# Weight units loaded as two transfers of 4096-byte rows in place of one of 8192-byte rows, on eight cores

## The chip, the cores and the metric

One Trainium2 chip. The kernel runs on its 8 cores at once, each on 64 of the 512 tokens; no core sends anything to another, and each reads all weights from memory itself. The metric is the device time of the slowest core in microseconds (us), less is better.

## What is computed

One encoder block in float32. A state-space mixer and a sliding-window attention work side by side on the same projection, a gate merges them, and a SwiGLU feed-forward network follows.

```python
h = rms_norm(x, norm1_g)                       # x: 512 tokens x 2048
proj = h @ w_in                                # 2048 x 6400: u, q, k, v, two gates
y_a = s5_mixer(u, ...)                         # scan over the tokens, then z * sigmoid(z @ w_glu)
y_b = sink_window_attention(q, k, v, sinks)    # chunks of 64, window of 128 keys
merged = sigmoid(ga) * (y_a @ w_a) + sigmoid(gb) * (y_b @ w_b)
x = x + merged @ w_o
h2 = rms_norm(x, norm2_g)
x = x + (silu(h2 @ w_gate) * (h2 @ w_up)) @ w_down    # 2048 x 5632, twice, and 5632 x 2048
out = rms_norm(x, normf_g)
```

## The kernel before

**The weights.** All matrices but the one for u are laid out on the host in units: `unit_layout` makes each unit an array of 128 rows by 2048 float32 (1 MiB, contiguous in memory, a row of 8192 bytes for each SBUF partition). A unit holds four tiles of 128 input channels by 512 output columns. `UNITS` lists the 210 units in the order in which TensorE uses them: q (8), k and v (2), g (32), b (8), l (4), a (8), o (16), then gate and up (`w_G` and `w_U`, 44 each, taken in turn), then d (44). `ORDER`, written out by hand, sets the order of the work of all engines.

**The ring.** Units land in 16 to 19 buffers of 8 KB per partition (`ring`, one SBUF tensor for each place of `PLACES`). `PLACE[u]` is the buffer of unit u, `BEFORE[u]` the unit that used it last, and `NTH[u]` how many units used that buffer ahead of u. Each buffer has a semaphore of its own, `raw_here[p]`. A transfer adds 16 to it when it has landed, so unit u is there when the semaphore has reached 16 * (NTH[u] + 1): that is `arrived(u)` (L307 to L309).

**The queue.** SyncE (SP) issues nearly all transfers from one queue, in program order: first x and the weights of u in eight groups (L399 to L412), in rows of 256 to 2048 bytes, then `load(u)` for all units. `load` waits until TensorE is through with the buffer's last unit (`units_done`), issues the transfer (L389), and goes on. For the last 24 units (`CLOSE`) it waits besides until the unit four places ahead has landed (`FLIGHT`, L387), so that no more than four are under way. The last two units are already loaded in halves (L395, L397), and their second halves have semaphores of their own.

**TensorE.** `stream` (L986 to L1007) takes two units at a time, one for each half of the array's output rows. It waits until both have arrived, runs eight matmuls for the pair (L1005, 128x64 by 128x512), and counts `units_done`. Before the units, up to 90 us, it works on u (L984). The other engines turn, scan, gate and normalise between blocks; none of them issues weights of the ring.

```python
raw_here = [sem(f"raw_here{i}") for i in range(len(PLACES))]
...
for u in us:
    pe.wait_ge(*arrived(u))
```

Of the kernel before, what the change touches and what calls it, by code (L numbers as in the profile page):

```python
# [35 lines left out]
UNIT = UK * NB  # L36
# [42 lines left out]
UNITS, INDEX, BLOCK, BEGUN = [], {}, {}, {}  # L79
# [13 lines left out]
def weight_unit(job, i, side):  # L93

    if job == "kv":
        return "k", i
    per, n = DEPTH_OF[job[0]] // UK, int(job[1:])
    if job[0] == "F":
        return "GU"[side], n * per + i
    return job[0], (2 * n + side) * per + i  # L100


def last_unit(job):

    return INDEX[job, DEPTH_OF[job[0]] // UK - 1, 1] + 1
# [14 lines left out]
PLACE, BEFORE, NTH = {}, {}, {}  # L120
# [48 lines left out]
def build(nc, x_t, weights, lam_p, b_p, c_p, vecs_p, sinks_p, ident_p, bias_p, u_s, out_t):  # L169
    with ExitStack() as ctx:  # L170
        base = -(-nc.sbuf_base // 32) * 32

        def at(name, shape, kb, dt=F32):
            off = base + int(kb * 1024)
            assert off + 4 * int(np.prod(shape[1:])) <= nc.sbuf_usable_end, name
            return nc.alloc_sbuf_tensor_at(name, shape, dt, offset=off)

        def sem(name):
            return ctx.enter_context(nc.semaphore(name))


        ring = [at(f"ring{i}", [P, UNIT], kb) for i, kb in enumerate(PLACES)]
# [85 lines left out]
        raw_here = [sem(f"raw_here{i}") for i in range(len(PLACES))]  # L268
# [37 lines left out]

        def arrived(u):  # L307

            return raw_here[PLACE[u]], 16 * (NTH[u] + 1)  # L309

        def turn_read(nb):

# [45 lines left out]
        @block.sync  # L358
        def _(sp):
            def load(u):  # L360
                name, i = weight_unit(*UNITS[u])
                p = PLACE[u]
                if BEFORE[u] is not None:

                    sp.wait_ge(units_done, BEFORE[u] + 1)
                elif u < FIRST and p in (13, 10):

                    sp.wait_ge(k_done, 8 if p == 13 else 12)
                elif u >= FIRST and p == 18:

                    sp.wait_ge(bu_done, HT)
                    sp.wait_ge(past_seen, HT)
                elif u >= FIRST and p in (5, 16):

                    sp.wait_ge(y_done, 2)
                elif u >= FIRST and p == 17:

                    sp.wait_ge(units_done, last_unit("g3"))
                    sp.wait_ge(past_ready, HT)
                    sp.wait_ge(zz_ready, 1)  # L380
                elif u >= FIRST and p == 1:

                    sp.wait_ge(mrg_ready, 2)
                unit = weights[name][i]
                if u >= CLOSE:

                    sp.wait_ge(*arrived(u - FLIGHT))  # L387
                if u < len(UNITS) - 2:
                    sp.dma_start(ring[p][:, :], unit).then_inc(raw_here[p], 16)  # L389
                elif u == len(UNITS) - 1:  # L390

                    before = weights[name][weight_unit(*UNITS[u - 1])[1]]
                    for h in range(2):
                        part = slice(UNIT // 2 * h, UNIT // 2 * h + UNIT // 2)
                        sp.dma_start(ring[PLACE[u - 1]][:, part], before[:, part]  # L395
                                     ).then_inc(last_here[0] if h else raw_here[PLACE[u - 1]], 16)
                        sp.dma_start(ring[p][:, part], unit[:, part]).then_inc(last_here[1] if h else raw_here[p], 16)  # L397

            for g, (k0, n, _, _) in enumerate(GROUPS):  # L399
                if k0 >= 12:  # L400

                    sp.wait_ge(k_done, k0 - 10)
                sp.dma_start(x_raw[g][:, :, TOK:], x_t[:, k0:k0 + n, 0:T - TOK]).then_inc(x_here[g], 16)
                sp.dma_start(x_raw[g][:, :, 0:TOK], x_t[:, k0:k0 + n, T - TOK:]).then_inc(x_here[g], 16)
                w_k = weights["u"][:, :, P * k0:P * (k0 + n)].rearrange("c p n -> p c n")
                if g == 0:
                    sp.dma_start(w_raw[g][:, 0:4, :], w_k[:, 0:4, :]).then_inc(w_here[g], 16)
                    sp.dma_start(w_raw[g][:, 4:8, :], w_k[:, 4:8, :]).then_inc(w_here0, 16)
                else:
                    sp.dma_start(w_raw[g][:, :, :], w_k).then_inc(w_here[g], 16)  # L410
                if g == 2:
                    sp.dma_start(bb[:, 0:2, :, :], b_p).then_inc(b_here, 16)  # L412
            for u in range(len(UNITS)):
                load(u)
            for i in range(2):

                sp.wait_ge(out_ready, i + 1)
                sp.dma_start(out_t[:, 8 * i:8 * i + 8, :], xo[:, 8 * i:8 * i + 8, :]).then_inc(out_st, 16)
            sp.wait_ge(out_st, 32)
# [543 lines left out]
        def _(pe):  # L963
# [22 lines left out]
            def stream(job, i0, i1):  # L986

                nb, kt = BLOCK[job], DEPTH_OF[job[0]]
                if i0 == 0:
                    pe.wait_ge(*fed[job[0]])  # L990
                    if nb >= 2:
                        pe.wait_ge(g_ready, nb - 1)
                    else:
                        pe.wait_ge(u_out, 2 + nb)
                for i in range(i0, i1):
                    us = [INDEX[job, i, e] for e in range(2)]
                    for u in us:
                        pe.wait_ge(*arrived(u))
                    for j in range(UK):
                        k = UK * i + j  # L1000
                        for e, u in enumerate(us):
                            if us[1] == len(UNITS) - 1 and j == UK // 2:
                                pe.wait_ge(last_here[e], 16)
                            rows = slice(64 * e, 64 * e + 64)
                            ins = mm(acc[nb % 2][rows, :], still[job[0]][:, k, :], k_tiles(ring[PLACE[u]], NB)[:, j, :],  # L1005
                                     start=k == 0, stop=k == kt - 1)
                    ins.then_inc(units_done, 2)  # L1007
# [71 lines left out]
            for step in ORDER[1:]:  # L1079
                kind, _, rest = step.partition(" ")  # L1080
                if step == "kv":
# [4 lines left out]
                    for i in range(2):  # L1086
                        pe.wait_ge(*arrived(u + i))
                        w = k_tiles(ring[PLACE[u + i]], P)
                        for k in range(KT):
                            for e in range(2):  # L1090
                                rows, flags = slice(64 * e, 64 * e + 64), dict(start=k == 0, stop=k == KT - 1)
                                if i == 0:
                                    ins = mm(out_[rows, 0:KEYS], w[:, k, rows], xg[:, :, k, :], **flags)
                                else:
                                    ins = mm(out_[rows, KEYS:2 * KEYS], xg[:, e, k, :], w[:, k], **flags)
                        ins.then_inc(units_done, 1)
# [223 lines left out]
```

## Time and profile before

| | us |
|---|---|
| median of 3 runs | 729.12 (727.48 to 755.23) |
| the profiled execution, device time | 725.74 |
| its span on the slowest core (core 5) | 724.0 |
| spans of the eight cores | 718.1 to 724.0 |
| TensorE matmul busy on core 5 | 588.5 (81%) |
| DMA queue of SP: packets | 43648 |
| bytes moved | 236.62 MB, mean 327 GB/s |

The profile is one execution. The span runs from the first to the last instruction on a core; the device time of the same execution is 1.7 us longer than the slowest core's span. A packet is one contiguous piece that one of the core's 16 DMA engines moves (or the four bytes with which it counts the semaphore). "DMA share" is the mean share of time in which these 16 engines had a packet under way. MB and GB/s are decimal.

### The profile page before, as it was taken

The page shows a single profiled execution, that of the slowest core. Times are in us where ns is not written, and L with a number is a line of the kernel's source. Part 1 is how long each engine was busy: PE and PEld are TensorE (multiplying, and loading weights), DVE is VectorE, ACT ScalarE, POOL GpSimd, SP SyncE. Part 2 cuts the span into 40 slices and gives each one's busy share as a digit, 9 for nine tenths or more (in the row PEclk, how much of TensorE's full clock was granted, in tenths as well). Part 3 has the DMA queues.
Part 4 walks back from the last instruction along what each step waited for, and adds up shares of the span by engine and source line. Part 5 has one row for each costly group of instructions (what it writes and reads, how often), then busy time and mean ns, then how long its engine had stood idle before and what let it go on. Part 6 is the DMA issues. An engine that isn't in the chain of part 4 may idle for free.

```text
span 724.0 us, 7353 instructions; the slowest of 8 cores (718.1 to 724.0 us)
## 1 busy us (share of the span) xinstructions
PE 588.5 (81%) x3029; PEld 269.2 (37%) x3029; DVE 200.6 (28%) x421; ACT 107.6 (15%) x196; POOL 22.4 (3%) x35
## 2 busy tenths in 40 slices
PE   8999999999979479999898677767575775676765
PEld 7888856544434222233342222222221221222222
DVE  4997510599999710000100000000000000000002
ACT  5454441143121010001110000000000000001000
POOL 0000002023010000000000000000000000000000
PEclk9999999999988667788889999899999999989999
DMA  8999999999999999999999999999999999999994
GB/s 228 272 296 349 333 311 314 343 344 341 345 326 343 343 333 335 344 341 346 339 334 340 344 346 343 327 341 339 348 339 335 340 342 343 338 320 347 339 313 128
DMA packets 44752, 236.62 MB, mean 327 GB/s; under 512 B 6416, under 2 KB 15760, under 8 KB 17968
## 3 DMA queue, kind: packets, MB, share of 16 engines
q1 hardware_dynamic: 43648, 233.85, 96.1%
q10 hardware_dynamic: 864, 1.72, 0.8%
q0 software_dynamic: 208, 0.59, 0.4%
q8 instruction: 24, 0.39, 0.2%
q14 instruction: 8, 0.07, 0.0%
HBM read 235.56 MB, written 0.52 MB: 326 GB/s over the span
## 4 chain that ended last, share of the span: by engine, by line
DMA 45%; PE 39%; DVE 13%; issue 1%; ACT 1%; SPq 1%; DVEq 0%
DMA ring<-w_U 25%; PE acc L1005 22%; DMA ring<-w_d 19%; PE side L984 6%; DVE tmp L148 3%; PE turn L984 3%; PE acc L984 3%; DVE own L151 2%; DVE own L149 2%; DMA w_raw<-w_u 1%; PE turn L1237 1%; PE side L1155 1%; DVE power L337 1%; DVE b_tmp L338 1%; PE side L1141 1%
## 5 line engine op out<-in xcount | busy, mean ns | idle before, releaser
L1005 PE MATMUL acc<-ring,xg 128*64 128x512 f32 x1024 | 253.9, 644 | 59.5 <-DMA ring<-w_U 59.0
L1005 PEld LDWEIGHTS acc<-ring,xg 128*64 128x64 f32 x1024 | 81.2, 146 | 211.6 <-issue 210.4
L1005 PE MATMUL acc<-ring,m_t 128*64 128x512 f32 x352 | 90.7, 658 | 41.4 <-DMA ring<-w_d 39.9
L1005 PEld LDWEIGHTS acc<-ring,m_t 128*64 128x64 f32 x352 | 30.7, 149 | 99.4 <-issue 96.8
L953 DVE SCALAR_TENSOR_TENSOR s_c<-s_b,turn 128x256 f32<-128x256 f32 x11 | 4.6, 421 | 224.3 <-ACT s_b L644 224.3
L1005 PE MATMUL acc<-ring,mrg 128*64 128x512 f32 x128 | 35.3, 721 | 1.5 <-DVE mrg L943 1.5
L547 ACT ACTIVATE g_sb<-acc,col 128x512 f32<-128x512 f32 x11 | 7.6, 687 | 150.9 <-PE acc L1005 149.3
L699 DVE TENSOR_TENSOR w_low<-w_raw,wk_hi 128x1024 fp32r<-128x1024 f32 x16 | 19.6, 1225 | 18.2 <-ACT wk_hi L497 16.2
L984 PE MATMUL side<-wk_hi,xk_hi 128*128 128x512 f32 x64 | 20.2, 392 | 1.6 <-ACT wk_hi L493 1.3
L1005 PE MATMUL acc<-ring,ya 128*64 128x512 f32 x64 | 19.4, 774 | 2.2 <-DVE ya L935 2.2
L984 PE MATMUL side<-w_low,xk_hi 128*128 128x512 f32 x64 | 20.1, 391 | 0.1
L984 PE MATMUL side<-wk_hi,x_low 128*128 128x512 f32 x64 | 20.0, 389 | 0.0
L1237 PEld LDWEIGHTS turn<-ident,g_sb 128*128 128x128 f32 x96 | 10.6, 146 | 24.4 <-issue 17.5
L1005 PEld LDWEIGHTS acc<-ring,mrg 128*64 128x64 f32 x128 | 10.5, 162 | 24.6 <-issue 22.9
L919 DVE SCALAR_TENSOR_TENSOR g_sb<-acc,resid 128x512 f32<-128x512 f32 x1 | 0.7, 692 | 66.6 <-PE acc L1005 66.6
L1237 PE MATMUL turn<-ident,g_sb 128*128 128x128 f32 x96 | 16.7, 300 | 2.9 <-ACT g_sb L547 2.9
L1005 PE MATMUL acc<-ring,yb 128*64 128x512 f32 x64 | 16.8, 678 | 0.7 <-ACT yb L601 0.7
L898 DVE SCALAR_TENSOR_TENSOR g_sb<-acc,resid 128x256 f32<-128x256 f32 x2 | 0.8, 421 | 58.6 <-PE acc L1005 58.6
L489 ACT ACTIVATE xk_hi<-x_raw,vecs 128x512 fp32r<-128x512 f32 x16 | 11.6, 722 | 36.3 <-PE side L984 36.1
L497 ACT ACTIVATE wk_hi<-w_raw 128x1024 fp32r<-128x1024 f32 x15 | 15.7, 1048 | 3.1 <-DMA w_raw<-w_u 3.1
L547 ACT ACTIVATE g_sb<-acc 128x512 f32<-128x512 f32 x7 | 4.2, 594 | 69.7 <-PE acc L1005 69.7
L148 DVE TENSOR_TENSOR tmp<-tmp,a_dup 128x512 f32<-128x512 f32 (+1 forms) x30 | 14.2, 473 | 0.9
(225 smaller groups left out, 543.6 us busy)
## 6 DMA issues: line engine op xcount, KB each, us to landing
ring<-w_G SPq DMA_DIRECT2D x44, 1024.0 KB, 33.2
ring<-w_U SPq DMA_DIRECT2D x44, 1024.0 KB, 33.6
ring<-w_d SPq DMA_DIRECT2D x42, 1024.0 KB, 13.2
ring<-w_g SPq DMA_DIRECT2D x32, 1024.0 KB, 13.9
ring<-w_o SPq DMA_DIRECT2D x16, 1024.0 KB, 19.7
ring<-w_q SPq DMA_DIRECT2D x8, 1024.0 KB, 19.0
ring<-w_b SPq DMA_DIRECT2D x8, 1024.0 KB, 15.8
ring<-w_a SPq DMA_DIRECT2D x8, 1024.0 KB, 17.4
```

The lines of the kernel that those rows point to most:

```text
L148: mine(v.tensor_tensor(t, prev.unsqueeze(2).to_broadcast(shape), a.unsqueeze(1).to_broadcast(shape), ALU.mult))
L149: mine(v.tensor_tensor(into, cur, t[:, :, 0], ALU.add))
L151: return v.tensor_tensor(by_part, by_part, t[:, :, 1].rearrange("p n (r g) -> p n r g", r=2)[:, :, ::-1, :], ALU.add)
L337: mine.count(v.tensor_tensor(power[:, gs, :, new], power[:, gs, :, old], a_re, ALU.mult))
L338: mine(v.tensor_tensor(t, power[:, gs, :, old], a_im, ALU.mult))
L489: run(xk_hi[k % 2][:, :], x_of(x_raw, k), ACT.Copy, scale=vecs[:, k:k + 1]).then_inc(xhi_ready, 1)
L497: run(w_hi, w_of(w_raw, k), ACT.Copy).then_inc(whi_ready, 1)
L547: run(g_sb[nb % 2][:, :], acc[nb % 2][:, :], ACT.Copy, scale=scale).then_inc(g_ready, 1)
L699: v.tensor_tensor(w_of(w_low, k), w_of(w_raw, k), wk_hi[k % 2][:, :].bitcast(F32).rearrange("p (c n) -> p c n", n=P), ALU.subtract).then_i ...
L984: return mm(u_bank[i][:, :], x, w, start=start, stop=stop)
L1005: ins = mm(acc[nb % 2][rows, :], still[job[0]][:, k, :], k_tiles(ring[PLACE[u]], NB)[:, j, :], start=k == 0, stop=k == kt - 1)
L1237: ins = flip(turned_into[:, i], g_sb[nb % 2][:, P * i:P * i + P], ident[:, :])
```

## The change

Each full unit, 208 of the 210, is loaded by two transfers, one of columns 0 to 1023 and one of columns 1024 to 2047 of all 128 rows. Both add 16 to the buffer's semaphore, so a unit is there when it has grown by 32. The last two units were loaded in halves before, and their loads are as they were; the first half of each counts on `raw_here`, hence 32 for each earlier unit and 16 for this one.

```diff
         def arrived(u):
 
-            return raw_here[PLACE[u]], 16 * (NTH[u] + 1)
+            return raw_here[PLACE[u]], 32 * NTH[u] + (32 if u < len(UNITS) - 2 else 16)
 ...
                 if u < len(UNITS) - 2:
-                    sp.dma_start(ring[p][:, :], unit).then_inc(raw_here[p], 16)
+                    for h in range(2):
+                        part = slice(UNIT // 2 * h, UNIT // 2 * h + UNIT // 2)
+                        sp.dma_start(ring[p][:, part], unit[:, part]).then_inc(raw_here[p], 16)
```

Nothing moves on the compute engines; only the semaphore values that they wait for change. On SP each row becomes two. In the queue of SP near the end of the kernel, where the wait for the unit four places ahead stands (`raw_here0` and so on; `ring_54` and the like are buffers of the ring), there was before:

```order
224 L389 DMA ring_54<-w_d 128x2048 [waits raw_here0,units_done]
225 L389 DMA ring_65<-w_d 128x2048 [waits raw_here2,units_done]
226 L389 DMA ring_55<-w_d 128x2048 [waits raw_here3,units_done]
227 L389 DMA ring_56<-w_d 128x2048 [waits raw_here4,units_done]
228 L389 DMA ring_66<-w_d 128x2048 [waits raw_here5,units_done]
```

and at the same place after the change:

```order
407 L391 DMA ring_54<-w_d 128x1024 [waits raw_here0,units_done]
408 L391 DMA ring_54<-w_d 128x1024
409 L391 DMA ring_65<-w_d 128x1024 [waits raw_here2,units_done]
410 L391 DMA ring_65<-w_d 128x1024
411 L391 DMA ring_55<-w_d 128x1024 [waits raw_here3,units_done]
412 L391 DMA ring_55<-w_d 128x1024
```

The waits stand ahead of the first half of a unit alone; the second half follows at once. The order of the units and of the waits is the same.

## Rows read from the trace of the kernel before

**Rows 1.** The page: the span in 40 slices, clock, DMA share and rate:

```profile
PE   8999999999979479999898677767575775676765
PEclk9999999999988667788889999899999999989999
DMA  8999999999999999999999999999999999999994
GB/s 228 272 296 349 333 311 314 343 344 341 345 326 343 343 333 335 344 341 346 339 334 340 344 346 343 327 341 339 348 339 335 340 342 343 338 320 347 339 313 128
```

**Rows 2.** The page: packets by size (each limit includes the smaller), and SP's queue:

```profile
DMA packets 44752, 236.62 MB, mean 327 GB/s; under 512 B 6416, under 2 KB 15760, under 8 KB 17968
q1 hardware_dynamic: 43648, 233.85, 96.1%
```

**Rows 3.** The chain of waits, core 5, in order of time: start us, us, what:

```profile
375.46 37.12 DMA ring<-w_U
...
702.70 9.65 DMA ring<-w_d
...
712.49 4.38 PE acc L1005 x16
```

**Rows 4.** The waits of TensorE, core 5: total us, times, longest us:

```profile
PE acc L1005 <- DMA ring<-w_U: 59.0, 29, 3.2
PE acc L1005 <- DMA ring<-w_d: 39.9, 20, 3.6
```

**Rows 5.** Windows, core 5: us, PE PEld DVE ACT POOL busy, PEclk, DMA share, GB/s:

```profile
20.00:40.00 20.00, 20.00 (x90) 16.53 (x89) 19.52 (x41) 9.69 (x16) 0.00 (x0) 1.00 0.98 287
400.00:550.00 150.00, 104.39 (x414) 36.87 (x416) 5.05 (x12) 6.43 (x12) 0.00 (x0) 0.92 1.00 341
600.00:650.00 50.00, 32.98 (x126) 11.26 (x124) 0.00 (x0) 0.00 (x0) 0.00 (x0) 0.90 0.99 333
```

**Rows 6.** SP's queue, core 5, us 24:36 and then us 400:550: packets, MB, share:

```profile
q1 hardware_dynamic: 2987, 3.40, 94.3%
...
q1 hardware_dynamic: 7011, 51.06, 99.7%
```

**Rows 7.** Windows, core 3, while the halved units land (columns as in 5):

```profile
704.00:706.00 2.00, 2.00 (x12) 0.74 (x10) 0.00 (x0) 0.00 (x0) 0.00 (x0) 1.00 1.02 412
```

**Rows 8.** Issues of SP at L389, us 400:500, core 5: ns min/median/max:

```profile
L389 SPq DMA_DIRECT2D ring<-w_G x17: 437/2462/3272, 399.9 to 498.2; - x17
L389 SPq DMA_DIRECT2D ring<-w_U x17: 2330/2940/7482, 400.4 to 499.0; - x17
...
DMA to landing us min/median/max: 32.1/33.6/37.6
```

**Rows 9.** The same, core 5, us 610:690:

```profile
L389 SPq DMA_DIRECT2D ring<-w_d x21: 327/328/2876, 608.3 to 689.2; - x21
...
DMA to landing us min/median/max: 11.4/12.2/31.2
```

## The prediction

> **What bounds the kernel now.** I read the slices of the page first, since they tell which resource is full and when. The DMA engines stand at 9 tenths or more from the second slice to the last but one, at 340 GB/s or so, while TensorE falls to 5 to 7 tenths in the second half [rows 1]. The chain of waits says the same in another way: from 375 us on it is made almost wholly of transfers of the ring, the first listed piece 37.12 us long, and the last piece that is not tail is a half of a last unit, which starts at 702.70 and lands 9.65 us later. After it only 4.38 us of matmuls and the last norm are left [rows 3]. TensorE waits 59.0 us for `w_U` and 39.9 us for `w_d`, in 49 short waits of at most 3.6 us [rows 4]: it uses each unit as soon as it lands. The windows give the share by stage: 1.00 at 341 GB/s between 400 and 550 us, 0.99 at 333 in the stretch where SP keeps no more than four units under way [rows 5]. So the end is set by one queue that never runs empty, and what counts is how long the 16 engines take for 208 full units, that is 208 x 1.0486 MB = 218.1 MB, at 341 GB/s 639.6 us. A change of that rate by 1% is 6.4 us at the end, in whichever stage it falls, because the queue is busy in all of them. The clock and every compute wait lie beside it.
>
> **Part 1: more packets.** A full unit has 128 rows, 8 for each engine, and each engine adds one packet of 4 bytes to count the semaphore. Now an engine moves 8 packets and 1; after the change it moves 16 and 2. The page's size classes bear the first half out: 44752 - 17968 = 26784 packets have 8 KB or more, and 208 x 128 = 26624 of them are unit rows [rows 2], so a row is not cut up before it is moved. The change adds 9 packets per unit and engine, 208 x 9 = 1872 on each engine.
>
> What does one more packet cost? Two rows with very different packet sizes give a straight line. Between 400 and 550 us SP's queue had 7011 packets of 51.06 MB in 99.7% of 16 x 150 us, which is 341.3 ns for a mean of 7283 bytes; between 24 and 36 us it had 2987 of 3.40 MB in 94.3% of 16 x 12 us, 60.6 ns for 1138 bytes [rows 6]. The slope is 280.7 ns / 6145 B = 0.0457 ns per byte, and what is left at no bytes is 60.6 - 52.0 = 8.6 ns per packet. If all of that reached the end, the cost would be 1872 x 8.6 ns = 16.1 us, 77 ns on the 3.07 us that a unit takes. That is the upper end.
>
> The lower end of this term is zero, by the late windows of another core [rows 7]. Near 704 us core 3 has nothing left but the last units, which are loaded in halves already, in the very rows of 4096 bytes of the changed kernel, and its 16 engines, at share 1.02, move 412 GB/s. Other cores have finished their loads at about that time. So engines that carry rows of 4096 bytes could move some 400 GB/s, and the 341 of the long stages is what something behind them, shared with other cores, hands out. An engine that spends 9 ns more between rows then waits 9 ns less for its next bytes. The spare room is (412 / 1.02) / 341 = 1.18, against a need of 1.025.
>
> I take a third of the upper end, 5.4 us. The nearest row is the one of 4096-byte rows, which speaks for nothing at all; but it is two microseconds of one core in a quiet moment, and the stretch from 20 to 40 us is 20 us of full load where small rows bring no more than 287 GB/s at a share of 0.98 [rows 5]. There the cost of small packets is not swallowed, so I don't set it at zero.
>
> The Trainium skill, page "DMA: Bandwidth & Descriptors", section "Rules for kernel authors", speaks against the change: for the highest bandwidth it wants 128 partitions and at least 1 MiB per DMA, and the section "Anatomy of one DMA" puts a fixed cost of about 2.0 us beside the bytes on each. By that price, paid one after another, 208 more transfers would add some 416 us; an estimate from that page. The trace disagrees for a full queue: a unit takes 33.6 us from issue to landing and yet one lands every 3.07 us, so fixed parts of eleven transfers lie over each other [rows 8]. The sum by the page's price would be 1140 us, by the rows it is the one below.
>
> **Part 2: SP issues twice as much.** Where SP isn't held, an issue takes 0.33 us [rows 9]; two take 0.66 us for a unit that needs 3.07 us on the engines. In the last 24 units SP waits for a landing first, but three more units, over 9 us of work, are under way then, and the first half still goes out as early as before. Cost 0; if that cover went (one unit under way) each of 24 units would be late by 0.33 us, 8 us. Nobody but the two stores of the output is queued behind them.
>
> **Part 3: the queue's reach.** In the feed-forward stage an issue takes 2.5 to 2.9 us, with some of 7.5 us, instead of 0.33 [rows 8]: SP is held because the queue is full, with 33.6 / 3.07 = 11 units in it. If what is full is counted in packets or transfers, the changed kernel holds 5 to 6 units, and landing takes 17 us from issue. That order is first in, first out, and 17 us still covers the longest issue, so I cost it at 0. Its bound is the stretch with four units under way: 333 in place of 341 GB/s [rows 5], 2.4%, over the 310 us of that stage (290 to 600 us) 7.4 us. If it is counted in bytes, nothing changes.
>
> **Part 4: the count.** A pair of units is there when all four halves are. The second half of the later unit is the last piece in the queue in both kernels, so TensorE is released at the same place. No wait is added, and nothing else moves. Cost 0.
>
> **Part 5: the memory's side.** A half takes 4096 bytes of every 8192 of the unit, and its other half is read a moment later. No row shows this for a long stretch. On the gain side, the best slice of the page has 349 GB/s [rows 1]; if the whole ran at that, 218.1 MB would take 624.9 us, 14.7 less. On the loss side the nearest row is the 287 GB/s of the u weights, which are read in pieces of 512 to 2048 bytes from rows of 8192 [rows 5]. The loss is bounded in part 1 by the same rows. I take 0, between the two.
>
> **The sum.** 725.7 us (the profiled execution, span 724.0) + 5.4 = 731.1 us. The runs without a profile began at 727.5, 1.7 above the profiled one, and their median is 729.1. On that scale I predict 733 us, 0.5% over the median, a difference that a measurement of this kernel can hardly tell from none: about 2%, 14.6 us, is what it can tell.
>
> **The rivals.**
> A, slower: the packet cost reaches the end in full. The mechanism is that each engine is its own bottleneck: the time that it waits for bytes comes on top of each row and doesn't shrink. For it: the straight line [rows 6], in which a busy engine's time has a fixed part of 8.6 ns under full load. Against it: core 3's 412 GB/s, and a long-stage rate that is the same all over the page. Price 16.1 us, so 727.5 + 16.1 = 743.6, rounded 744. It decides at "slower by 2%" only if more than 14.6 / 16.1 = 91% gets through, or if part 3 adds to it (751).
> B, faster: smaller pieces share the memory better, and the rate rises to that of the best slice, 349. Price -14.7 us: 713. For it: the stretches are not equal, so something other than the engines sets them. Against it: no row of the long stages ties rate to piece size, and the small pieces of the start are slower. The Trainium skill gives numbers on this side: on "DMA: Bandwidth & Descriptors", section "iDMA fabric", a stream of 1 MiB DMAs with rows of 4 KiB brings about 702 GB/s for two cores that share a memory stack. By that number, 351 a core, 218.1 MB would take 621 us and the kernel 709; an estimate from that page, and no run here shows it yet.
> C, slower: the pieces with gaps between them are served worse. If a fifth of the way from 341 down to 287 were lost, the rate would be 330 and the cost 21 us: 749. Only the rows of the start speak for it, and they have pieces two to eight times smaller.
> D, the reach alone costs: 7.4 us over the forecast, 740.
> E, the change doesn't do what it says, because the issue merges both halves or rows were cut at 4 KB before. The size classes speak against it [rows 2]; the time would be that of now, 729.
>
> **How the numbers follow.** Forecast (a part of the packet cost, 727 to 738): 0.56. A: 0.15, of which a bit under half passes 2%. B: 0.08, half of it over 2%. C: 0.08. D: 0.08. E: 0.05. Faster by over 2%: 0.05. Slower by over 2%: 0.07 of A, 0.08 of C, 0.02 of D, 0.01 of the forecast, 0.18. Within 2%: 0.77. The range leaves out the far half of B and the far part of C and of A with part 3: 721 to 748 us.
>
> **What would show it.** In the changed profile SP's queue must have 29952 packets more, 73600, and those under 8 KB must rise by 53248 + 3328 to 74544. The window 400 to 550 us shows a share of 1.00 and a rate of 338 GB/s for the forecast, 333 for A, 349 for B, 330 for C. Issue to landing falls to about 17 us for a half in the feed-forward stage if the reach is counted in packets. The chain must still end in `w_d` with some 12 us of tail after it. The forecast is wrong if the rate of that window leaves 335 to 342, if TensorE's waits for transfers vanish, or if the DMA share falls below 0.98 in the long stages, which would mean that SP or the queue's reach had become the bound.

## The result and the profile after

The changed kernel took 756.9 us (median of 10 runs, 749.86 to 774.45) against 728.09 us for the old one (10 runs, 725.83 to 755.23). The ratio is 1.037, with a 95% interval of 1.0329 to 1.0411: slower by 3.7%, some 27 us. In some executions of every kernel here the cores of one die show a lower clock and take longer; the ratios, and the figures for cores over several executions, leave these out, so 1.037 is not the quotient of the two medians. I had predicted 733 us, with a range up to 748. The prediction was wrong, in the size and beyond its range.

The page of the changed kernel: the first lines are packets by size and SP's queue, then the slices of DMA share and rate (in GB/s, slowest core, core 2, span 754.6 us).

```profile
DMA packets 74706, 236.65 MB, mean 314 GB/s; under 512 B 9744, under 2 KB 19088, under 8 KB 74544
q1 hardware_dynamic: 73600, 233.86, 96.5%
...
DMA  8999999999999999999999999999999999999994
GB/s 220 297 301 314 317 312 345 309 333 333 329 340 332 317 317 317 331 317 313 334 302 315 330 314 299 318 332 310 333 329 323 318 320 330 321 297 314 327 319 165
```

The change does what it says: 73600 packets on SP's queue and 74544 under 8 KB, the numbers that the prediction gave. The share is as full as before [rows 1, 2], but the rate under it is lower in nearly all slices after the third. The same engines move fewer bytes while busy.

The windows of 400 to 550 us on three cores (columns as in [rows 5]; cores 1, 2 and 7 in this order), where all eight cores of the old kernel had 340 to 342 GB/s:

```profile
400.00:550.00 150.00, 104.52 (x418) 36.69 (x420) 5.05 (x12) 6.43 (x12) 0.00 (x0) 0.92 1.00 339
...
400.00:550.00 150.00, 103.93 (x392) 36.11 (x390) 5.05 (x12) 6.42 (x12) 0.00 (x0) 0.88 1.00 319
...
400.00:550.00 150.00, 100.55 (x384) 34.22 (x382) 5.05 (x12) 6.44 (x12) 0.00 (x0) 0.89 1.00 321
```

The cores part company: 339 GB/s on core 1, 319 on core 2. Their spans do the same, and the metric takes the slowest:

```profile
core 1: 735.6 us, clock 0.908
core 2: 754.6 us, clock 0.889
...
core 5: 734.5 us, clock 0.896
```

In the old kernel all eight spans lay between 718.1 and 724.0 us. The two profiled executions are 30.6 us apart by their longest spans, 754.6 and 724.0. The mean over the eight cores went from 721.9 to 746.7 us, so 24.8 of the 30.6 are lost by the cores in common, and 5.8 come from the slowest core standing further from the others.

The end of the chain of waits (start us, us, what) is no second loss. On core 2 of the changed kernel 48 matmuls follow the last landing on the chain:

```profile
722.47 12.70 DMA ring<-w_d
...
735.31 12.23 PE acc L1007 x48
```

The old kernel's slowest core, core 5, had only 16, 4.38 us [rows 3]. But its core 2 ended as here:

```profile
691.32 11.52 DMA ring<-w_d
...
702.98 12.27 PE acc L1005 x48
```

Over the eight cores the time from that landing to the end of the span is 11.6 to 19.5 us in the old kernel and 11.6 to 19.4 in the changed one. The landing itself comes later.

SP's issues on core 2 between 400 and 550 us show the queue's reach:

```profile
L391 SPq DMA_DIRECT2D ring<-w_G x48: 1037/1052/1978, 400.2 to 549.9; - x48
...
DMA to landing us min/median/max: 8.9/17.5/22.3
```

A half lands 17.5 us after its issue, in place of 33.6 for a unit [rows 8]: part 3 of the prediction was right in that the reach is not counted in bytes.

### The profile page after: what moved, and what is told of

Read it like the earlier page. It is cut to its first block, busy times and chain, and to the rows that moved or that the text cites. A ratio compares the mean times of both kernels' runs of the same rounds, so it can differ in the third digit from the quotient of the medians.

```text
span 754.6 us, 7561 instructions; the slowest of 8 cores (734.5 to 754.6 us)
## 1 busy us (share of the span) xinstructions
PE 606.0 (80%) x3029; PEld 275.3 (36%) x3029; DVE 200.7 (27%) x421; ACT 107.4 (14%) x196; POOL 22.5 (3%) x35
## 2 busy tenths in 40 slices
DMA packets 74706, 236.65 MB, mean 314 GB/s; under 512 B 9744, under 2 KB 19088, under 8 KB 74544
## 3 DMA queue, kind: packets, MB, share of 16 engines
q1 hardware_dynamic: 73600, 233.86, 96.5%
## 4 chain that ended last, share of the span: by engine, by line
PE 37%; DMA 33%; SPq 14%; DVE 12%; issue 2%; ACT 1%; DVEq 0%
PE acc L1007 22%; DMA ring<-w_U 18%; DMA ring<-w_d 13%; SPq L391 13%; PE side L986 5%; DVE tmp L148 3%; PE turn L986 3%; PE acc L986 3%; DVE own L151 2%; DVE own L149 2%; DMA w_raw<-w_u 1%; PE side L1157 1%; PE turn L1239 1%; DVE power L337 1%; DVE b_tmp L338 1%
## 5 line engine op out<-in xcount | busy, mean ns | idle before, releaser
L1007 PE MATMUL acc<-ring,xg 128*64 128x512 f32 x1024 | 269.9, 676 | 76.8 <-DMA ring<-w_U 76.2
L1007 PEld LDWEIGHTS acc<-ring,xg 128*64 128x64 f32 x1024 | 86.3, 153 | 239.5 <-issue 237.1
L1007 PE MATMUL acc<-ring,m_t 128*64 128x512 f32 x352 | 94.1, 687 | 36.7 <-DMA ring<-w_d 35.2
L1007 PEld LDWEIGHTS acc<-ring,m_t 128*64 128x64 f32 x352 | 31.7, 155 | 97.1 <-issue 95.3
L646 ACT ACTIVATE s_b<-turn 128x256 f32<-128x256 f32 x11 | 4.2, 383 | 73.5 <-PE turn L1239 73.5
```

## The experiments

Four things differ at once: size of the packets, number of transfers, reach of the queue, and gaps between the pieces in memory. The kernels below take them apart. They were measured in four series, and each ratio is to the old kernel on the same chip in the same series. The old kernel took 729.04 us in the first, 743.34 in the second (there cores 6 and 7 were some 11 us longer than the others in every kernel), 736.64 in the third and 737.83 in the fourth. So only ratios are compared between series, and even these with care.

**Number of transfers, first attempt.**

```diff
-                        sp.dma_start(ring[p][:, part], unit[:, part]).then_inc(raw_here[p], 16)
+                        rows = slice(64 * h, 64 * h + 64)
+                        sp.dma_start(ring[p][rows, :], unit[rows, :]).then_inc(raw_here[p], 16)
```

> Each full unit goes in two transfers of 64 partitions with rows of 8192 bytes, in place of two of 128 partitions with rows of 4096. As many transfers as in the changed kernel (416), but the data packets of the old one (26624); 208 more packets of 4 bytes on each engine. If the number of transfers is what costs: about 757 us, as changed. If the packets' size or the gaps between the pieces cost: 728 to 731 us. If the reach of SP's queue costs and is counted in transfers, landing takes some 17 us in the window 400 to 550 us and the time is near 757; if counted in packets, landing stays near 30 us and the time near 729.

It took 988.9 us, ratio 1.3415 (1.3269 to 1.356), which nothing in the expectation had foreseen. SP's queue between 400 and 550 us on the slowest core:

```profile
q1 hardware_dynamic: 5446, 35.70, 101.8%
```

That is 448.6 ns for a mean packet of 6555 bytes, where the line of the prediction gives 308. Halving by partitions brings a loss of its own, far larger than what was to be measured, so this run says nothing on the number of transfers. The next two do.

**Halves without gaps.** The host stores each unit as two contiguous blocks of 128 x 1024; the queue is that of the changed kernel.

```diff
-    return np.ascontiguousarray(w.reshape(-1, P, UNIT))
+    return np.ascontiguousarray(w.reshape(-1, P, 2, UNIT // 2).transpose(0, 2, 1, 3))
...
-                        sp.dma_start(ring[p][:, part], unit[:, part]).then_inc(raw_here[p], 16)
+                        sp.dma_start(ring[p][:, part], unit[h]).then_inc(raw_here[p], 16)
```

> The changed kernel with another layout in memory: each half unit is contiguous (128 rows of 4096 bytes one behind the other), so that no transfer leaves gaps. Packets, transfers and queue are those of the changed kernel. If memory serves pieces with gaps worse (rival C of the prediction): 728 to 735 us. If the packet size, the count of packets or the reach costs: 750 to 757 us.

743.33 us, ratio 1.0197 (1.0151 to 1.0243). It lies between the two cases: the packets cost about 14 us, and the rest of the 27 has to do with the gaps. All cores are alike again, with spans of 737.2 to 740.3 us and 329 to 331 GB/s in the window, where rival A had 333. Cores 0 and 7:

```profile
400.00:550.00 150.00, 99.36 (x404) 34.52 (x402) 5.05 (x12) 6.42 (x12) 0.00 (x0) 0.93 1.00 329
...
400.00:550.00 150.00, 102.38 (x402) 35.42 (x401) 5.05 (x12) 6.43 (x12) 0.00 (x0) 0.90 1.00 331
```

**One transfer per unit, rows of 4096.**

```diff
-                    sp.dma_start(ring[p][:, :], unit).then_inc(raw_here[p], 16)
+                    sp.dma_start(ring[p][:, :].rearrange("p (h c) -> p h c", h=2),
+                                 unit.rearrange("h p c -> p h c")).then_inc(raw_here[p], 16)
```

> One transfer per unit as in the old kernel, but of 256 rows of 4096 bytes, taken from the two contiguous halves of the unit. Data packets are those of the changed kernel, transfers and counting packets those of the old one. If packets of 4096 bytes cost wherever they come from: 750 to 757 us. If the number of transfers costs: 728 to 731. If the gaps alone cost: near 730. Landing of a unit in the window 400 to 550 us: near 18 us if the reach is counted in packets, near 33 if in transfers.

745.82 us, ratio 1.0219 (1.0182 to 1.0256): the same as with two transfers, within the intervals. The number of transfers costs nothing that can be seen; the small packets do. The time from issue to landing gives the unit of the reach:

```profile
DMA to landing us min/median/max: 21.7/22.8/26.6
```

It is 22.8 us, neither the 33 of a limit in transfers nor quite the 18 of one in packets. What exactly fills the queue stays open.

**The reach alone.**

```diff
-                if u >= CLOSE:
+                if u >= CLOSE or u >= 5:
 
-                    sp.wait_ge(*arrived(u - FLIGHT))
+                    sp.wait_ge(*arrived(u - (FLIGHT if u >= CLOSE else 5)))
```

> The old kernel, but SP waits before each unit until the unit five places ahead has landed, so that never more than five units (the reach that the changed kernel shows, 16 to 17.5 us of landing) are under way; rows of 8192 bytes, one transfer per unit. If the shorter reach is the cause: 745 to 757 us, with a rate near 320 GB/s between 400 and 550 us. If it isn't: 728 to 735 us, 335 to 341 GB/s.

728.2 us, ratio 0.9974 (0.9938 to 1.0009). Landing now takes 15.4 us and an issue 0.33, and the rate is 339 GB/s on the slowest core:

```profile
L389 SPq DMA_DIRECT2D ring<-w_U x24: 327/328/328, 401.2 to 544.2; - x24
...
DMA to landing us min/median/max: 14.6/15.4/16.8
```

Five units under way feed the engines as well as eleven, with rows of 8192 bytes. The reach is not the cause.

**Gaps at 8192 bytes.** All units stand in one array in the order of use, and the rows of two units alternate:

```diff
+    wall = np.stack([w[name][i] for name, i in (weight_unit(*unit) for unit in UNITS)])
+    wall = wall.reshape(-1, 2, P, UNIT).transpose(0, 2, 1, 3)
...
+                return wall[u // 2][:, u % 2, :]
```

> The old kernel (one transfer of 128 rows of 8192 bytes per unit), but all units stand in one array in the order of their use, and the rows of two consecutive units alternate, so that a transfer takes 8192 bytes of every 16384 and the next transfer the rest: the changed kernel's pattern at twice the size, with the old kernel's packets. If gaps cost whatever their size: 735 to 745 us. If the cost belongs to pieces of 4096 bytes at a step of 8192: 726 to 731 us.

Ratio 0.9956 (0.9925 to 0.9987), and its control, the same array without alternation (`return wall[u]`):

> The old kernel with all units in one array in the order of their use, each contiguous: the control for the kernels that lay units out anew. All theories: 727 to 731 us.

0.9953 (0.9927 to 0.9979). Gaps between pieces of 8192 bytes cost nothing.

**Still smaller packets.** One transfer per unit from four contiguous quarters: `.reshape(-1, P, 4, UNIT // 4).transpose(0, 2, 1, 3)` in the layout, and `rearrange("h p c -> p h c")` with h = 4 in the load.

> One transfer per unit from four contiguous quarters, rows of 2048 bytes: 24 packets more per unit and engine than the old kernel, 4992 in all, and no gaps. If every packet costs its 8.6 ns in full: 728 + 43 = 771 us (765 to 778 by the 7.6 and 10 ns that the halves from contiguous memory showed, 743.3 and 745.8 us). If the memory's limit swallows most and the halves lost for another reason: 745 to 755 us.

776.5 us, ratio 1.0426 (1.038 to 1.0473), that is 31.7 us on 743.3. The expectation had 43 us, or 37 to 50, so the full price was too much. Per added packet of an engine this is 31.7 us / 4992 = 6.3 ns, after 14.3 us / 1872 = 7.6 ns with halves and 16.0 us / 1664 = 9.6 ns with one transfer of 4096-byte rows. The cost grows with the number of packets; whether it grows more slowly than in proportion isn't shown. These three figures come from two series, and in the second one the only kernel with pieces of 4096 bytes (the next) cost 8.6 us, 4.6 ns a packet. The window of the slowest core has

```profile
q1 hardware_dynamic: 24170, 48.00, 97.8%
```

which is 97.1 ns for 1986 bytes; the line gives 8.6 + 90.8 = 99.4.

**Other steps.** The changed kernel's transfers with three halves alternating in memory (each piece 4096 of every 12288 bytes), and with four (4096 of every 16384):

```diff
+    wall = wall.reshape(-1, P, 2, UNIT // 2).transpose(0, 2, 1, 3).reshape(-1, 3, P, UNIT // 2).transpose(0, 2, 1, 3)
...
+                return [wall[(2 * u + h) // 3][:, (2 * u + h) % 3, :] for h in range(2)]
```

> The changed kernel's transfers and packets, but the rows of three consecutive halves alternate in memory, so that a transfer takes 4096 bytes of every 12288. If any gap costs: 755 us or more (the gaps are twice as long). If the cost is that of always the same half of each 8192 bytes: as from contiguous halves, 741 to 747 us.

Ratio 1.0116 (1.0076 to 1.0155), in the series with the two longer cores. To compare it with the changed kernel and the contiguous halves, all of them ran again in one series, with the step of 16384 (3 replaced by 4) beside them.

> The changed kernel again, unedited, beside the next three on one chip. Ratio to the old kernel 1.033 to 1.041, as measured.

1.0403 (1.0333 to 1.0473).

> Contiguous halves again. If the gaps cost some 13 us besides the packets, the ratio is 1.015 to 1.024 and clearly under that of the changed kernel on the same chip.

1.0195 (1.0167 to 1.0224): 15 us under the changed kernel on the same chip. The window of 400 to 550 us shows least of this difference: there the mean rate over the eight cores is 328 GB/s with contiguous halves and 327 in the changed kernel. Between 250 and 400 us it is 327 against 321, between 60 and 150 us 328 against 310.

> Step of 12288 again. If the cost is that of always the same half of each 8192 bytes: the ratio of the contiguous halves, 1.012 to 1.024. If any gap costs: that of the changed kernel or more, 1.037 and up.

1.0229 (1.0169 to 1.029). A gap as such is harmless: with a step of 12288 it costs what contiguous halves cost.

> As the last, but four consecutive halves alternate, so that a transfer takes 4096 bytes of every 16384. If steps that hit the same quarter of each 16384 bytes load the memory unevenly, this is worse than the changed kernel: 1.05 and up. If only the gap's presence counts: 1.037. If the step of 12288 is harmless because the halves of a row are then read far apart in time: 1.02 as well.

1.0299 (1.0277 to 1.0321). Above the contiguous halves and under the changed kernel. That fits none of the three expectations. The spans of the cores in the third series say more. For each execution I took the mean over the eight cores and how far the longest core stands above it; the table has the medians over the executions:

| kernel | executions | mean of the cores, us | longest core above it, us |
|---|---|---|---|
| old | 5 | 731.4 | 3.5 |
| contiguous halves | 4 | 746.4 | 2.7 |
| step of 12288 | 4 | 747.1 | 3.4 |
| step of 16384 | 4 | 753.6 | 3.1 |
| changed, step of 8192 | 3 | 752.9 | 11.1 |

So the cost of the packets and the cost of the step look different. The packets cost all cores much the same, 15 us in the mean. The steps of 8192 and 16384 cost some 7 us more in the mean, both alike. Only the step of 8192 pulls the cores apart besides, and this puts another 8 us on the metric, which counts the slowest core. The first measurement of the changed kernel had it too: there the longest core stood 5.8 to 11.9 us above the mean in seven executions.

**Is it the step, or that neighbours are read one after the other?** Step 8192 as in the change, but the other half of each row belongs to the transfer 14 places later:

```diff
+    wall = wall.reshape(-1, P, 2, UNIT // 2).transpose(0, 2, 1, 3).reshape(-1, 2, 14, P, UNIT // 2).transpose(0, 2, 3, 1, 4)
+    wall = wall.reshape(-1, P, 2, UNIT // 2)
...
+                far = [divmod(2 * u + h, 28) for h in range(2)]
+                return [wall[14 * g + n % 14][:, n // 14, :] for g, n in far]
```

> The changed kernel's transfers, packets and step (4096 bytes of every 8192), but the other half of each row belongs to the transfer 14 places later, some 21 us later, in place of the next one. If always the same half of each 8192 bytes is what costs: 1.033 to 1.045. If it costs that neighbouring halves are read shortly after each other: 1.015 to 1.024, as from contiguous halves.

1.0383 (1.0321 to 1.0444), the changed kernel's ratio, though from another series and another chip. What costs is the step of 8192 with pieces of 4096, not that the neighbouring half comes next. SP's queue in the window, slowest core of this kernel and then, in a fence of its own, of the contiguous halves in the third series:

```profile
q1 hardware_dynamic: 13167, 47.95, 98.6%
```

```profile
q1 hardware_dynamic: 13449, 48.97, 100.0%
```

The rates of the cores spread again as well: 320 to 331 GB/s here, 326 to 329 there. Cores 6 and 7 of this kernel (both had 328 there):

```profile
400.00:550.00 150.00, 112.69 (x396) 37.34 (x392) 5.05 (x12) 6.42 (x12) 0.00 (x0) 0.80 1.00 320
400.00:550.00 150.00, 113.60 (x408) 37.44 (x404) 5.05 (x12) 6.42 (x12) 0.00 (x0) 0.80 1.00 328
```

**Larger packets.** Where two consecutive units lie in neighbouring buffers, one transfer of 2 MiB loads both:

```diff
+                if PAIRED[u // 2]:
+                    if u % 2 == 0:
...
+                        sp.dma_start(wide[PLACE[u]][:, :], wall[u // 2]).then_inc(arrived(u)[0], 16)
```

> Where two consecutive units lie in neighbouring buffers (50 of 105 pairs), one transfer of 2 MiB with rows of 16384 bytes loads both; the others as in the old kernel. 9 packets fewer per engine and pair, 450 in all. If each packet costs 8 ns on the way to the end: 3.6 us less than the kernel with the units in order (e9), ratio to the old kernel 0.988 to 0.993. If above 8192 bytes nothing is left to gain: as e9, 0.993 to 0.998.

1.001 (0.9977 to 1.0043), and its control in the same series:

> The units in one array in the order of use, contiguous, 8192-byte rows: control for e7. It was 0.9953 (0.9927 to 0.9979); the same again, or 1.000 if that was chance.

1.0001 (0.9971 to 1.0031). Packets of 16384 bytes bring nothing in time, and the 0.5% of the units in order did not come back on another chip. At 8 ns a packet 3.6 us, 0.5%, should have been saved. The rate between 400 and 550 us did rise, from 336 to 338 GB/s on the control's cores to 338 to 340, but the end came no sooner. The intervals only just exclude a gain of 0.5%. So a full price per packet is measured between rows of 8192 and 2048 bytes and not above. No version beats the old kernel clearly.

## Why the prediction was wrong

- **What bounds the kernel: right.** The DMA engines stay full and the time follows their rate. The forecast named its own sign of being wrong, a rate outside 335 to 342 between 400 and 550 us; it was 319 on the slowest core.
- **Part 1, the upper end: right as a size.** 16.1 us if all packet cost reached the end; contiguous halves cost 14.3 us (ratio 1.0197).
- **Part 1, the choice: the first step that failed.** I took a third, 5.4 us, because core 3 moved 412 GB/s with such rows while the long stages gave 341 [rows 7], and reasoned that an engine that spends 9 ns more on packets waits 9 ns less. It doesn't: measured were 14.3 and 16.0 us, nearly all of the upper end. The row was read wrongly. I wrote that other cores had finished by then. In the same two microseconds of the old kernel all eight cores were still loading, at 193 to 412 GB/s, 2303 together, against 2725 between 400 and 550 us. Cores 2 and 6:

```profile
704.00:706.00 2.00, 2.00 (x6) 0.61 (x4) 0.00 (x0) 0.00 (x0) 0.00 (x0) 0.50 0.98 305
...
704.00:706.00 2.00, 2.00 (x10) 0.78 (x11) 0.00 (x0) 0.00 (x0) 0.00 (x0) 1.00 1.01 371
```

I had picked the fastest core of a short and uneven moment. Such moments exist at full load too: in the changed kernel core 2, at 319 GB/s in the mean of 400 to 550 us, has slices of 3.75 us with 230 and with 395 GB/s.

The straight line of the loaded stretches [rows 6] was the better witness. In the window of the contiguous halves in the third series a packet takes 2400 us / 13449 = 178.5 ns for 3641 bytes; the line gives 8.6 + 166.3 = 174.9. That is within 2%, but the part left over the bytes, the one that matters, is 12.2 ns here and 6.3 ns with rows of 2048 bytes, in place of 8.6. That what the engines wait for comes on top by the byte, and is not used up by the packets, is the reading that fits these two kernels. The larger packets, which saved no time, don't fit it, so the mechanism behind the price is not settled.

- **Part 2, SP's double work, and part 4, the count: consistent with 0**, since one transfer and two per unit gave the same time.
- **Part 3, the reach: right.** It fell to half and costs nothing. Its bound of 7.4 us, from the stretch with four units under way, was far too high: five under way everywhere gave 0.9974.
- **Part 5, the memory's side: the second step that failed.** I set it at 0. It is the difference of 1.037 and 1.0197, 12.6 us, and 15 us in the third series, half of it in the mean of the cores and half in the slowest one. Rival C had the right kind of cause, but its condition was wrong: I took the gaps for what costs, and it is the step of 8192 (or 16384) with pieces of 4096. The longer gaps at a step of 12288, and gaps between rows of 8192, are free. That the cores could part company had no term at all.
- **The sum.** The measured 26.9 us (0.037 x 728.09) are 14.3 for the packets and 12.6 for the step; that they add up is no test, as the second is taken as the difference. I treated A and C as alternatives, with 0.15 and 0.08, and bounded the range by one at a time. A came true with nearly its full price, a cost of C's kind came with it, and neither excludes the other. That is why even the range missed.
- **The numbers for a pair of cores on the page "DMA: Bandwidth & Descriptors"** of the Trainium skill (section "iDMA fabric", 702 GB/s with rows of 4 KiB, 351 a core) fell as well: with all eight cores loading, these runs have 326 to 332 per core with contiguous rows of 4096 bytes and 319 to 339 with the step. The fixed cost of 2.0 us for each DMA (section "Anatomy of one DMA", which describes DMAs issued from GpSimd; these come from SP) was not paid one after another: 208 transfers more made no difference, 1.0197 against 1.0219. The rule to keep DMAs at 1 MiB or more ("Rules for kernel authors") pointed the right way for this change, but the run with one 1 MiB transfer of 4096-byte rows, 1.0219, shows that it was not the transfer's size.

**What stays open.** Why the step of 8192 costs, and why it parts the cores, isn't settled. That steps of 8192 and 16384 cost something and 12288 nothing would fit a memory in which the address decides which part serves a piece; no run here tests that directly. And if a step of 8192 left half of the memory idle, the kernel with the halves far apart, in which fourteen transfers in a row use the same half of each 8192 bytes, should have lost far more than the changed one, and it lost the same.

## What to carry to other kernels

When the DMA queue is full all the time, count packets per engine and give each its price, here 5 to 10 ns for rows from 8192 down to 2048 bytes; don't let one core's fast two microseconds persuade you that the wait for the memory will swallow it, and look at what the other cores do in the same window. If a transfer must be cut, lay the pieces out contiguously: the changed kernel cost 1.037, and the same transfers from contiguous halves 1.0197. Cutting it by partitions cost far more. The number of transfers, and units under way beyond five, cost nothing here. When the slowest of eight cores is the metric, look at the mean of the cores and at the longest one apart. And when two costs are independent, the range has to hold their sum.

## What the runs showed of the hardware

- Transfers that cover 64 of the 128 partitions, with rows of 8192 bytes, ran at 234 to 301 GB/s on the eight cores at a share of 1.01 to 1.02, in place of 340 to 342. The slowest core's window is below. The Trainium skill, page "DMA: Bandwidth & Descriptors", section "The descriptor swizzle", says that in a transfer to 128 partitions each engine writes a port of its own, half of the ports serving partitions 0 to 63. Engines that share ports would fit the longer packets; no run here tests it.

```profile
400.00:550.00 150.00, 92.49 (x335) 32.90 (x333) 5.56 (x15) 8.35 (x13) 0.00 (x0) 0.83 1.02 238
```

- Rows of 16384 bytes for 50 of 105 pairs of units saved no time over rows of 8192: 1.001 against 1.0001 of the control.
- Pieces of 4096 bytes at a step of 8192 cost 1.7 to 2.1% of the time more than contiguous ones, at 16384 1.0%, and at 12288 0.3%, which is within the intervals.
